# Biases of the chunk products: copied into PSUM by ScalarE instead of added by two-row products

## The chip, the cores and the metric

The kernel runs on the eight cores of one Trainium2 chip, each core on its own 2048 tokens of the prompt and 16 of the 128 sample rows, with no exchange between cores. The metric is the device time of the slowest core in microseconds. Engines are named as in the profile: PE (TensorE, matrix products), DVE (VectorE), ACT (ScalarE), POOL (GpSimd), SP (SyncE).

## The reference, cut to what matters

Two layers. Each normalises its input, projects it by one matrix into five blocks (`a_in`, `a_gate`, `u`, `v`, `b_gate`, 512 columns each), runs two branches, and adds the output projection to the residual. The branch that matters here mixes positions inside chunks of 128:

```
vn = rmsnorm(v per head) * v_norm_g
s  = einsum('hij,bcjhd->bcihd', tril(w_s), vn) + b_s[:, :, None]     # bias by head and position i
b_out = u * s * silu(b_gate)
```

The bias `b_s` has one value for each head and position in the chunk, the same for every channel `d` of the head. The other branch pools over 2, 4, 8 and 16 positions. At the end stands a last normalisation.

## The kernel before

The 2048 tokens of a core are worked in groups of 512 (`GT`, four chunks, `TPG`). An item is one group in one layer; the order of the eight items is groups 0 and 1 in layer 0, groups 0 and 1 in layer 1, then the same for groups 2 and 3. `run_item(n)` writes out by hand the order of the instructions of an item, and every engine runs its own list in that order; waits are on semaphores between the lists. There is no planner. `hooks_of(n)` puts extra work at named places (`at("bg")`): the sample rows in items 1 to 5, the preparation of `wsT` and of the biases in item 0.

An item goes through these products on PE: `v` for four tiles (`proj_tm`, line 547), `a_in`, `a_gate`, `b_gate` with the four `pool_mm` between (line 1027), then `pool_mm(3)` and `u_mm(0)`; then the four bias products (`bias_mm`, line 1056), and in turn `chunk_mm(0)`, `chunk_mm(1)`, `u_mm(1)`, `chunk_mm(2)`, `u_mm(2)`, `chunk_mm(3)`, `u_mm(3)` (chunk products on line 1065); then the output projection (line 1098). The outputs are transposed against the tokens: partitions hold channels of a head, columns hold tokens. So the bias varies along the columns and is the same on all partitions.

`bias_mm` writes it as a product over two rows: the left operand is `ones` (two rows of ones), the right one `bias2`, whose two rows are the bias rounded to bf16 and the rest of it, also in bf16. The four heads take their rows from partitions 0, 32, 64 and 96, and write four PSUM banks. The chunk products add onto these (`start=False`). `bias2` is made by `prep_bias` in the head of item 0, six DVE instructions on a float tile loaded by SP (`bsr_h`, 128 x 258).

The six float PSUM banks go round in a ring (`bankF`). The four banks of the chunk products were last read by the SiLU of `b_gate` 2, the DVE product of `pool_mm(1)`, the SiLU of `b_gate` 3 and the DVE product of `pool_mm(2)`.

ACT's list around the place: the four SiLU of `b_gate` (line 1037), the three scales of the next item's normalisation (`nrm.scale`, line 504, items 1 to 6), then what `bg` brings: `s_scale` of the sample rows (line 691) in items 1 and 3. In the last item, which has no next one, ACT gets at this place a Sqrt whose purpose is to load its table (line 1074). Later in the list stand the DMA transposes of the scaled rows into `hT` (`norm_dt`) and, in items 2 and 4, of the sample's `ds_s` into `dsT`.

The weights come through the POOL queue, converted from float to bf16 on the way, in the order written down at the start: `x` tiles 1 to 3, the five blocks of `win` of layer 0, `wsk` (mask and `w_s` of layer 0), the first half of `wout`, `x` tiles 4 and 5, the second half of `wout`, `x` tiles 6 and 7, the sample's state, and from item 0's `bg` on the second layer's. Item 0 uses `wout` half by half: four products of tiles with the first half, then with the second.

Of the kernel before, what the change touches and what calls it, by code (L numbers as in the profile page):

```python
# [6 lines left out]
F32 = mybir.dt.float32  # L7
# [19 lines left out]
TPG = 4  # L27
# [121 lines left out]
class Banks:  # L149
    def __init__(self, tensors, tag):  # L150
        self.t = tensors
        self.bufs = [Buf(f"{tag}{i}") for i in range(len(tensors))]
        self.nxt = 0

    def alloc(self):
        i = self.nxt
        self.nxt = (self.nxt + 1) % len(self.t)
        return self.t[i], self.bufs[i]

def build_program():  # L160
    nc = bass.Bass("TRN2", target_bir_lowering=False)
    S = Sched()
# [13 lines left out]
    vng_d = din("vng_h", [2, 128, WB])  # L176
    bsr_d = din("bsr_h", [128, 258])
    wout_d = din("wout_h", [2, 2, 128, 4096])
# [14 lines left out]
    with ExitStack() as es:  # L193
# [3 lines left out]
        def ps(name, shape, dt):  # L197
# [27 lines left out]
        epsb = sb("epsb", [128, 1], F32)  # L225
        ones = sb("ones", [128, 128], BF16)
        bias2 = sb("bias2", [128, 2, 128], BF16)
        ssx = sb("ssx", [128, 96], F32)
# [34 lines left out]
        yd = d_sb[:, :, :].rearrange("p g t -> p (g t)").bitcast(F32)  # L263
        bsf = g_bc[:, 0:256]
        m01 = g_bc[:, 256:258]
        bhif = Tt[:, 0, 0:256]
        bhi = hb[:, 1, 0:256]
        blo = hb[:, 2, 0:256]

# [6 lines left out]
        ALIAS = {  # L276
            "bhif": ["T0"], "bhi": ["hb1"], "blo": ["hb2"], "mixTs": ["hTs"], "bsf": ["g_bc2"],
            "vnf": ["vnf_q0", "vnf_q1", "vnf_q2", "vnf_q3"],
# [72 lines left out]
        for t in range(1, 4):  # L351
            load_tile(t, eng=POOL)
        ldma(g_bc[:, 0:258], bsr_d[:, :], buf("bsf"))
        load_win(0, C_V)
# [5 lines left out]
        load_win(0, C_U)  # L360
        stage(stg[:, 0:640], wsk_d[:, 0:640], [buf("mask"), buf("wsf0")], eng=POOL)
        load_wout(0, (0,))
        load_tile(4, eng=POOL)
# [17 lines left out]
        S.emit(DVE, lambda h: h.memset(mix[:, 0, :], 0.0), writes=[buf("mix0")])  # L381
        S.emit(DVE, lambda h: h.memset(ones[:, :], 1.0), writes=[buf("ones")])
        S.emit(DVE, lambda h: h.memset(ss4[:, :, :], 0.0), writes=[buf("ss4")])
# [6 lines left out]
        def prep_ws(l):  # L390
            stage_ops.append(S.emit(DVE, lambda h: h.tensor_tensor(
                out=wsT[:, l, :, :], in0=wsf[l], in1=mask.unsqueeze(1).broadcast_to([128, 4, 128]), op=ALU.mult),
                reads=[buf(f"wsf{l}"), buf("mask")], writes=[buf(f"wsT{l}")]))

        def prep_bias():
            bb = buf("bsf")
            S.emit(DVE, lambda h: h.tensor_copy(out=bhi, in_=bsf), reads=[bb], writes=[buf("bhi")])
            S.emit(DVE, lambda h: h.tensor_copy(out=bhif, in_=bhi), reads=[buf("bhi")], writes=[buf("bhif")])
            S.emit(DVE, lambda h: h.tensor_tensor(out=bsf, in0=bsf, in1=bhif, op=ALU.subtract),
                   reads=[bb, buf("bhif")], writes=[bb])  # L400
            S.emit(DVE, lambda h: h.tensor_copy(out=blo, in_=bsf), reads=[bb], writes=[buf("blo")])
            S.emit(DVE, lambda h: h.tensor_scalar(out=bhif, in0=bhi, scalar1=m01[:, 0:1], scalar2=None, op0=ALU.mult),
                   reads=[buf("bhi"), bb, buf("blo")], writes=[buf("bhif")])
            S.emit(DVE, lambda h: h.scalar_tensor_tensor(out=bias2[:, :, :].rearrange("p l i -> p (l i)"), in0=blo,
                                                         scalar=m01[:, 1:2], in1=bhif, op0=ALU.mult, op1=ALU.add),
                   reads=[buf("blo"), buf("bhif"), bb], writes=[buf("bias2")])

# [156 lines left out]
        def colmm(l, lhsT, jobs, reads, tbank=False):  # L564

            if tbank:
                pt, pfb = bankT.alloc()
                pf = pt[:, :].bitcast(F32)
            else:
                pf, pfb = bankF.alloc()  # L570

            def f(h):
                r = None
                for k in range(8):
                    for q, rhs in enumerate(jobs):
                        w = rhs(k)
                        r = h.matmul(out=pf[Q[q], 0:w.shape[-1]], lhsT=lhsT(k), rhs=w, start=(k == 0), stop=(k == 7))  # L577
                return r
            S.emit(PE, f, reads=reads, writes=[pfb])
            return pf, pfb  # L580
# [184 lines left out]
        def s_pool(l):  # L765
            pP, pPb = bankF.alloc()

            def f_pl(h):
                r = None
                for g in range(4):  # L770
                    r = h.matmul(out=pP[0:NS, g * 128:(g + 1) * 128], lhsT=dsT[:, g, :], rhs=wpool[:, l, g, :],
                                 start=True, stop=True)
                return r
            S.emit(PE, f_pl, reads=[buf("dsT"), buf(f"wpool{l}")], writes=[pPb])
            S.emit(DVE, lambda h: h.tensor_tensor(out=psc_bc, in0=pP[0:NS, :], in1=psc_bc, op=ALU.mult),
                   reads=[pPb, buf("psc_bc")], writes=[buf("psc_bc")])
            S.emit(POOL, lambda h: h.tensor_tensor(out=mixs[:, 0:WA], in0=psc_bc, in1=sga_s, op=ALU.mult),  # L777
                   reads=[buf("psc_bc"), buf("sga_s")], writes=[buf("mixs")], part=True)
# [119 lines left out]
        def hooks_of(n):  # L898

            hk = {}  # L900
            if n in (1, 3):
                l = n // 2
                hk["a"] = [lambda: s_square(l)]
                hk["ag"] = [lambda: s_rstd(l)]
                hk["bg"] = [lambda: s_scale(l)]
                hk["o1"] = [lambda: s_tr(l)]
            if n in (2, 4):
                l = n // 2 - 1
                hk["v"] = [lambda: s_gain(l)]
                hk["ag"] = [lambda: s_proj(l), lambda: s_v(l), lambda: s_a(l), lambda: s_gate(l, 0), lambda: s_gate(l, 1)]  # L910
                hk["bg"] = [lambda: s_u(l), lambda: s_v2(l)]
                hk["h1"] = [s_tr_ds]
                hk["h2"] = [lambda: s_u2(l)]
                if l == 0:
                    hk["v"] += [lambda: load_wout(1, deps=stage_ops)]
                hk["h3"] = [lambda: s_pool(l)]
                hk["o1"] = [lambda: s_mix(l)]
                hk["o3"] = [lambda: s_out(l)]
            if n == 5:
                hk["v"] = [s_final]  # L920
            if n == 0:
                hk["pre"] = [prep_bias]
                hk["bg"] = [lambda: prep_ws(0), load_second]
            if n == 1:
                hk["h0"] = [lambda: prep_ws(1)]
                for j in range(4):
                    hk.setdefault(f"h{j}", []).append(lambda j=j: state_sum(0, 3 - j))
                    hk.setdefault(f"o{j}", []).append(lambda j=j: state_sum(1, 3 - j))
                hk["o3"] += [state_move, prep_end]
            return hk  # L930
# [13 lines left out]
        def run_item(n):  # L944
# [90 lines left out]
            for hh in range(4):  # L1035
# [3 lines left out]
                if hh:  # L1039
                    pool_mm(hh - 1)  # L1040
            if nrm is not None and n > 0:
                for i in range(NHB):
                    nrm.scale(i)
            at("bg")
# [5 lines left out]

            def bias_mm(banks):
                def f(h):
                    r = None
                    for hh in range(4):
                        q = slice(32 * hh, 32 * hh + 2)
                        r = h.matmul(out=banks[hh][0][:, 0:GT].rearrange("p (c i) -> p c i", c=TPG), lhsT=ones[q, :],  # L1056
                                     rhs=bias2[q, l, :].unsqueeze(1).broadcast_to([2, TPG, 128]), start=True, stop=False)
                    return r
                S.emit(PE, f, reads=[buf("bias2"), buf("ones")], writes=[b for _, b in banks])

            def chunk_mm(hh, pf, pfb):
                def f(h):
                    r = None
                    for c in range(TPG):
                        r = h.matmul(out=pf[:, c * 128:(c + 1) * 128], lhsT=vn_sb[:, c, hh * 128:(hh + 1) * 128],  # L1065
                                     rhs=wsT[:, l, hh, :], start=False, stop=(c == TPG - 1))
                    return r
# [9 lines left out]
            u_mm(0)  # L1077
            banks = [bankF.alloc() for _ in range(4)]
            bias_mm(banks)
            chunk_mm(0, *banks[0])  # L1080
# [160 lines left out]
def _consts():  # L1241
    inv = np.zeros((4, 16), dtype=np.float32)
    for g, w in enumerate(WINDOWS):
        for t in range(16):
            inv[g, t] = 1.0 / min(t + 1, w)
    m01 = np.zeros((4, 32, 2), dtype=np.float32)
    m01[:, 0, 0] = m01[:, 1, 1] = 1.0
    ident = np.eye(128, dtype=np.float32)
    mask = np.triu(np.ones((128, 128), dtype=np.float32))
    return ident, np.broadcast_to(inv.reshape(1, 64), (128, 64)), m01, mask  # L1250

# [47 lines left out]
```

How the kernel before makes its waits and increments, by code:

```python
    def run_engine(self, e, h, sems):  # L135
        waited = {}
        for op in self.ops[e]:
            for d in op.deps:
                key, val = d.tok
                if waited.get(key, 0) < val:
                    h.wait_ge(sems[key], val)
                    waited[key] = val
            ins = op.fn(h)
            if op.dma is not None:
                ins.then_inc(sems[op.dma], 16)
            elif op.used:
                ins.then_inc(sems[e], 1)
# [1076 lines left out]
def run_sync(S, h, sems):  # L1224
    waited = {}
    ops = S.ops[SP]
    for n, op in enumerate(ops):
        for d in op.deps:
            key, val = d.tok
            if waited.get(key, 0) < val:
                h.wait_ge(sems[key], val)
                waited[key] = val
        if n == len(ops) - 1:
            break
        ins = op.fn(h)
        if op.dma is not None:
            ins.then_inc(sems[op.dma], 16)
```

## Time and profile before

| what | value |
|---|---|
| median of 3 runs | 446.84 us (446.76 to 447.45) |
| profiled execution, span of the slowest core (core 3) | 445.5 us; the page gives no other time of this execution |
| spans of the eight cores | 442.1 to 445.5 us |
| granted TensorE clock, core 3 | 0.997 of full speed |
| PE busy | 424.4 us (95%) |
| DVE, ACT, POOL busy | 297.7, 176.6, 154.7 us |
| PE instructions of the bias products | 32, in 8 groups of 4 |

The span goes from the first to the last instruction of the core, and the runs' time holds a little more than that. PE's busy time has matrix products only; the loading of their left operands (PEld) lies beside. A product's duration of some 380 ns is its way through the array; products follow one another every 0.22 us. The time line merges instructions of one line: its second number goes from the first start to the last end. The DMA engines are busy at 0.9 or more from about 10 to 100 us.

### The profile page before, as it was taken

Reading aid. Unit: us, or ns where it says so; the run is one execution under the profiler, and the core shown is the slowest. Engines: PE = TensorE matmul, PEld = TensorE weight load, DVE = VectorE, ACT = ScalarE, POOL = GpSimd, SP = SyncE. Lnnn points to the kernel's source line nnn. Section 1 sums busy time; section 2 is a strip of 40 time slices with the busy share of each in tenths; the row PEclk is TensorE's granted clock in tenths of the full one; section 3 lists DMA queues with packets and bytes.
Section 4 is the critical chain, followed back from the end, with each engine's and each line's share of the span. In section 5 each row is a group of like instructions: output and inputs, shape, how many; then the busy total and the mean of one; then the engine's idle time right before and its main releaser. Section 6 shows DMA issues by size and latency. Waiting matters only on the chain.

```text
span 445.5 us, 7755 instructions; the slowest of 8 cores (442.1 to 445.5 us)
## 1 busy us (share of the span) xinstructions
PE 424.4 (95%) x2335; PEld 195.6 (44%) x2335; DVE 297.7 (67%) x637; ACT 176.6 (40%) x298; POOL 154.7 (35%) x250
## 2 busy tenths in 40 slices
PE   2888999999999999999999999999999999999993
PEld 1433445444444444444444444444444444444442
DVE  1766646676985687966587666777657655877654
ACT  2434144374123834348233761137312561343235
POOL 8454001710035453751047282082003410462042
PEclk9999999999999999999999999999999999999998
DMA  6999999991709915730548005000060004330013
GB/s 199 177 172 167 213 244 221 177 164 24 99 7 160 160 28 128 224 109 2 60 126 285 8 9 97 1 30 3 3 96 1 2 0 59 89 137 28 1 48 141
DMA packets 36120, 43.43 MB, mean 97 GB/s; under 512 B 27448, under 2 KB 28112, under 8 KB 34512
## 3 DMA queue, kind: packets, MB, share of 16 engines
q0 software_dynamic: 4288, 20.45, 24.3%
q1 hardware_dynamic: 5296, 14.88, 10.8%
q10 hardware_dynamic: 26496, 7.62, 9.8%
q8 instruction: 19, 0.31, 0.3%
q14 instruction: 21, 0.17, 0.1%
HBM read 42.19 MB, written 10.09 MB: 117 GB/s over the span
## 4 chain that ended last, share of the span: by engine, by line
PE 88%; DMA 6%; POOL 2%; issue 1%; DVE 1%; ACT 1%; POOLq 0%; another core or an unknown queue 0%; ACTq 0%; DVEq 0%
PE pF L547 59%; PE pF L1098 23%; DMA win<-win_h 6%; PE pF L1065 2%; PE pF L1027 2%; PE pT L577 1%; POOL win L324 1%; PE pF L577 1%; PE pF L1056 1%; POOL hT L871 1%; PE pT L514 0%; POOL xg L311 0%; POOLq L1202 0%; ACT hT L887 0%
## 5 line engine op out<-in xcount | busy, mean ns | idle before, releaser
L547 PE MATMUL pF<-hT,win 128*128 128x512 bf16 x1024 | 231.3, 379 | 2.8 <-DMA win<-win_h 1.9
L547 PEld LDWEIGHTS pF<-hT,win 128*128 128x128 bf16 x1024 | 98.6, 98 | 118.8 <-issue 5.5
L1098 PE MATMUL pF<-wout,mix 128*128 128x512 bf16 (+1 forms) x520 | 112.5, 376 | 1.1 <-DMA wout<-wout_h 0.9
L1098 PEld LDWEIGHTS pF<-wout,mix 128*128 128x128 bf16 x520 | 50.4, 98 | 60.7 <-issue 2.6
L1107 DVE TENSOR_TENSOR xg<-pF,xg 128x512 f32<-128x512 f32 (+1 forms) x65 | 43.3, 679 | 33.5 <-PE pF L1098 33.1
L455 POOL TENSOR_SCALAR ssx<-ssx 128x1 f32<-128x1 f32 (+3 forms) x24 | 14.6, 607 | 135.7 <-ACT vscr L492 127.7
L547 PE MATMUL pF<-win,hT 128*128 128x512 bf16 x256 | 56.9, 379 | 0.1
L492 ACT ACTIVATE vscr<-xg 128x1024 bf16<-128x1024 f32 x40 | 42.2, 1056 | 33.5 <-DVE xg L1107 20.4
L504 ACT ACTIVATE hb<-xg,ssx 128x1024 bf16<-128x1024 f32 x28 | 30.7, 1141 | 58.8 <-POOL smpb L777 19.4
L633 ACT ACTIVATE vscr<-pF 128x512 f32<-128x512 f32 x32 | 19.1, 597 | 69.3 <-PE pF L547 56.4
L455 POOL TENSOR_SCALAR ss<-ss 128x4 f32<-128x4 f32 (+1 forms) x34 | 9.5, 281 | 94.6 <-DVE ss L636 94.0
L1030 DVE SCALAR_TENSOR_TENSOR mix<-pF,cpk,mix 128x512 bf16<-128x512 f32 x32 | 23.5, 748 | 24.9 <-PE pF L1027 24.9
L1002 ACT COPY a_sb<-pF 128x512 f32<-128x512 f32 x32 | 18.5, 586 | 51.2 <-DVE a_sb L590 25.1
L456 POOL TENSOR_TENSOR ss<-ss,nhalf 128x4 f32<-128x4 f32 (+1 forms) x34 | 36.1, 1061 | 5.0
L547 PEld LDWEIGHTS pF<-win,hT 128*128 128x128 bf16 x256 | 24.7, 98 | 29.8 <-issue 1.0
L648 DVE SCALAR_TENSOR_TENSOR vn_sb<-pF,ss,vg_bc 128x128 bf16<-128x128 f32 x120 | 33.7, 344 | 5.9 <-POOL ss L456 5.6
L1047 DVE TENSOR_TENSOR mix<-pF,mix 128x512 bf16<-128x512 f32 x32 | 22.1, 692 | 15.5 <-PE pF L547 15.1
L610 DVE TENSOR_TENSOR Tt<-Tt 128x512 f32<-128x512 f32 (+3 forms) x40 | 27.9, 697 | 4.2
L636 DVE TENSOR_REDUCE ss<-vscr 128x4 f32<-128x512 f32 x32 | 21.8, 681 | 12.6 <-ACT vscr L633 12.6
L1037 ACT ACTIVATE mix<-pF 128x512 bf16<-128x512 f32 x32 | 18.6, 596 | 25.5 <-PE pF L547 25.4
L619 DVE SCALAR_TENSOR_TENSOR d_sb<-hb,a_sb 128x512 bf16<-128x512 f32 x8 | 5.5, 693 | 26.1 <-POOL halo L617 26.1
L1069 DVE TENSOR_TENSOR mix<-pF,mix 128x512 bf16<-128x512 f32 x32 | 21.2, 685 | 1.0
(113 smaller groups left out, 335.9 us busy)
## 6 DMA issues: line engine op xcount, KB each, us to landing
win<-win_h POOLq DMA_DIRECT2D x8, 1024.0 KB, 48.2
y<-xg SPq DMA_DIRECT2D x12, 512.0 KB, 3.0
xg<-x SPq DMA_DIRECT2D x9, 512.0 KB, 5.1
wout<-wout_h POOLq DMA_DIRECT2D x4, 1024.0 KB, 33.8
xg<-x POOLq DMA_DIRECT2D x7, 512.0 KB, 47.5
win<-win_h POOLq DMA_DIRECT2D x4, 256.0 KB, 12.8
win<-win_h POOLq DMA_DIRECT2D x2, 512.0 KB, 20.2
wout<-stp_h POOLq DMA_DIRECT2D x2, 480.0 KB, 58.1
```

The costliest lines, as they stand in the source:

```text
L455: S.emit(POOL, lambda h: h.tensor_scalar(out=out, in0=ms, scalar1=EPS, scalar2=None, op0=ALU.add), reads=rd, writes=wr)
L456: S.emit(POOL, lambda h: h.tensor_tensor(out=out, in0=out, in1=expo, op=ALU.pow), reads=wr + [buf("nhalf")], writes=wr)
L492: S.emit(ACT, lambda h: h.activation(out=junk[:, 0:D], in_=xa, func=AF.Square, scale=RD, accum_out=ssx[:, c:c + 1]), reads=[xbuf(self.G, i ...
L504: S.emit(ACT, lambda h: h.activation(out=hb[:, i % NHB, :], in_=xa, func=AF.Copy, scale=rsx[:, c:c + 1]), reads=[xbuf(self.G, i), buf(f"rs ...
L547: r = h.matmul(out=out_ap, lhsT=lhsT(k), rhs=rhs(k), start=(k == 0), stop=(k == 7))
L610: S.emit(PENG, lambda h, dst=dst, src=src, c0=c_from, sh=shift: h.tensor_tensor(out=dst[:, c0:AW], in0=src[:, c0:AW], in1=src[:, c0 - sh:A ...
L636: S.emit(DVE, lambda h: h.tensor_reduce(out=ss4[0:nparts, c, :], in_=sq.rearrange("p (h d) -> p h d", h=4), axis=AX.X, op=ALU.add), reads= ...
L648: r = h.scalar_tensor_tensor(out=out[:, s], in0=pf[0:nparts, s], scalar=rs4[0:nparts, c, hh:hh + 1], in1=vg_bc[0:nparts, l, s], op0=ALU.mu ...
L1030: S.emit(DVE, lambda h: h.scalar_tensor_tensor(out=mix[:, g, :], in0=pf[:, 0:GT], scalar=psc[:, l, g, :], in1=mix[:, g, :], op0=ALU.mult, ...
L1047: S.emit(DVE, lambda h: h.tensor_tensor(out=mix[:, 4 + hh, :], in0=pf[:, 0:GT], in1=mix[:, 4 + hh, :], op=ALU.mult), reads=[pfb, buf(f"mix ...
L1098: r = h.matmul(out=pf[:, 0:w], lhsT=mix[:, k, i * 128:(i + 1) * 128], rhs=wout[l][:, hf, k, c0:c0 + w], start=(k == 0), stop=(k == 7))
L1107: S.emit(DVE, lambda h: h.tensor_tensor(out=xa, in0=pf[:, 0:c.stop - c.start], in1=xa, op=ALU.add), reads=[pfb, xbuf(G, i, c)], writes=[xb ...
```

## The change

The biases come as one row of 1024 floats (`bs_h`: two layers, four heads, 128 positions) and are loaded onto all 128 partitions as a float tile `bs_bc`, by a broadcast DMA of 128 times 4 KB in the POOL queue, after `wsk` and before the first half of `wout`. In each item ACT copies the bias of each head, repeated for the four chunks, into that head's PSUM bank (`seed`), and the chunk products add onto it. The bias products, `ones`, `bias2`, `prep_bias` and the load of `bsr_h` on SP are gone. The three `nrm.scale` of ACT move from before `at("bg")` to behind the four copies. `alloc` notes whether a bank was written over its whole width by products, and `alloc_seeded` asserts it. The scratch for the POOL queue's descriptors is set to 8192.

```diff
class Banks:
+        self.full = [False] * len(tensors)
...
-    def alloc(self):
+    def alloc(self, full=True):
         i = self.nxt
         self.nxt = (self.nxt + 1) % len(self.t)
+        self.full[i] = full
         return self.t[i], self.bufs[i]
 
+    def alloc_seeded(self):
+        assert self.full[self.nxt]
+        return self.alloc()
...
-    nc = bass.Bass("TRN2", target_bir_lowering=False)
+    nc = bass.Bass("TRN2", target_bir_lowering=False, dynamic_dma_scratch_size=8192)
...
-    bsr_d = din("bsr_h", [128, 258])
+    bs_d = din("bs_h", [1, 1024])
...
-        ones = sb("ones", [128, 128], BF16)
-        bias2 = sb("bias2", [128, 2, 128], BF16)
+        bs_bc = sb("bs_bc", [128, 2, 4, 128], F32)
...
         for t in range(1, 4):
             load_tile(t, eng=POOL)
-        ldma(g_bc[:, 0:258], bsr_d[:, :], buf("bsf"))
         load_win(0, C_V)
...
         stage(stg[:, 0:640], wsk_d[:, 0:640], [buf("mask"), buf("wsf0")], eng=POOL)
+        ldma(bs_bc[:, :, :, :].rearrange("p l h i -> p (l h i)"), bc(bs_d[0:1, :]), buf("bs_bc"), eng=POOL)
         load_wout(0, (0,))
...
-        S.emit(DVE, lambda h: h.memset(ones[:, :], 1.0), writes=[buf("ones")])
...
-        def prep_bias():
...
-                hk["pre"] = [prep_bias]
...
-            if nrm is not None and n > 0:
-                for i in range(NHB):
-                    nrm.scale(i)
             at("bg")
...
-            def bias_mm(banks):
...
-                S.emit(PE, f, reads=[buf("bias2"), buf("ones")], writes=[b for _, b in banks])
+            def seed(hh, pf, pfb):
+                S.emit(ACT, lambda h: h.copy(out=pf[:, 0:GT].rearrange("p (c i) -> p c i", c=TPG),
+                                             in_=bs_bc[:, l, hh, :].unsqueeze(1).broadcast_to([128, TPG, 128])),
+                       reads=[buf("bs_bc")], writes=[pfb])
...
                         r = h.matmul(out=pf[:, c * 128:(c + 1) * 128], lhsT=vn_sb[:, c, hh * 128:(hh + 1) * 128],
-                                     rhs=wsT[:, l, hh, :], start=False, stop=(c == TPG - 1))
+                                     rhs=wsT[:, l, hh, :], start=False, stop=(c == TPG - 1), skip_group_check=True)
...
             u_mm(0)
-            banks = [bankF.alloc() for _ in range(4)]
-            bias_mm(banks)
+            banks = [bankF.alloc_seeded() for _ in range(4)]
+            for hh in range(4):
+                seed(hh, *banks[hh])
+            if nrm is not None and n > 0:
+                for i in range(NHB):
+                    nrm.scale(i)
             chunk_mm(0, *banks[0])
```

## Rows read from the trace of the kernel before

**Rows 1.** Page, part 4: the chain that ended last, shares by engine.

```profile
PE 88%; DMA 6%; POOL 2%; issue 1%; DVE 1%; ACT 1%; POOLq 0%; another core or an unknown queue 0%; ACTq 0%; DVEq 0%
```

**Rows 2.** Waits of PE: line, releaser, us in total, times, longest.

```profile
PE pF L547 <- DMA win<-win_h: 1.9, 2, 1.7
...
PE pF L1098 <- DMA wout<-wout_h: 0.9, 1, 0.9
```

**Rows 3.** Time line of PE in item 1: start, us, instructions (first start to last end).

```profile
103.29 1.89 PE L547 MATMUL pF<-hT,win 128*128 128x512 bf16 x8
105.11 0.39 PE L1056 MATMUL pF<-bias,ones 2*128 2x512 bf16 x4
105.44 0.62 PE L1065 MATMUL pF<-wsT,vn_sb 128*128 128x128 bf16 x8
105.89 1.89 PE L547 MATMUL pF<-hT,win 128*128 128x512 bf16 x8
```

**Rows 4.** Groups by line and form, ACT: busy us, mean ns, idle before.

```profile
L1002 ACT COPY a_sb<-pF 128x512 f32<-128x512 f32 x32 | 18.5, 586 | 51.2 <-DVE a_sb L590 25.1 <-PE pF L547 14.5 <-POOL a_sb L590 8.8
...
L887 ACT ACTIVATE hT<-hT,ssx 128x512 f32<-128x512 f32 x3 | 2.1, 712 | 0.2 <-DVE ssx L865 0.2
...
L830 ACT ACTIVATE vscr<-xg 128x256 bf16<-128x256 f32 x2 | 0.8, 416 | 0.6 <-DVE xg L1107 0.5
```

**Rows 5.** Time line of ACT in item 1.

```profile
103.12 0.60 ACT L1037 ACTIVATE mix<-pF 128x512 bf16<-128x512 f32 x1 [1.35 <-PE pF L547]
103.61 3.22 ACT L504 ACTIVATE hb<-xg,ssx 128x1024 bf16<-128x1024 f32 x3
106.85 1.15 ACT L691 ACTIVATE smpb<-smp,ssx 16x1024 bf16<-16x1024 f32 x1
```

**Rows 6.** Chain that ended last, item 0: start, us, what.

```profile
65.71 0.14 issue
```

**Rows 7.** Time line of ACT in item 2.

```profile
156.09 3.21 ACT L504 ACTIVATE hb<-xg,ssx 128x1024 bf16<-128x1024 f32 x3
160.14 1.55 ACTq L672 DMA_TRANSPOSE dsT<-smpb  x1
```

**Rows 8.** Chain that ended last, item 2: start, us, what.

```profile
158.32 0.33 PE pF L1056 x4
...
164.82 0.32 PE pF L771 x4
```

**Rows 9.** DMA issue at 160.14: count, median us from issue to landing.

```profile
dsT<-smpb ACTq DMA_TRANSPOSE x1, 2.7
```

**Rows 10.** Time line of all engines in item 7.

```profile
416.50 1.28 ACT L1074 ACT_TABLE_LOAD   x1
417.79 0.20 ACT L1074 ACTIVATE fix_t<-epsb 128x1 f32<-128x1 f32 x1
...
418.66 1.89 PE L547 MATMUL pF<-hT,win 128*128 128x512 bf16 x8
```

**Rows 11.** Time line of POOL, issues in the head.

```profile
9.15 0.87 POOL L305 DMA_DIRECT2D wout<-wsk_h  x1
...
10.53 1.07 POOL L311 DMA_DIRECT2D xg<-x  x2
```

**Rows 12.** DMA issues at 9.15, 10.53 and 11.06, one by one: KB, us to landing.

```profile
wout<-wsk_h POOLq DMA_DIRECT2D x1, 320.0 KB, 41.3
...
xg<-x POOLq DMA_DIRECT2D x1, 512.0 KB, 47.5
...
xg<-x POOLq DMA_DIRECT2D x1, 512.0 KB, 48.2
```

**Rows 13.** DMA issues of `bsr` at 1.52 and of `fng` at 132.59.

```profile
g_bc<-bsr_h SPq DMA_DIRECT2D x1, 129.0 KB, 6.7
...
g_bc<-fng SPq DMA_DIRECT2D x1, 512.0 KB, 8.5
```

More of the change, by code:

```diff
@@ L263, in build_program @@
         yd = d_sb[:, :, :].rearrange("p g t -> p (g t)").bitcast(F32)
[L264 to L268, printed above, removed]
         pT = [ps(f"pT{i}", [128, D], BF16) for i in range(2)]
@@ L276, in build_program @@
         ALIAS = {
-            "bhif": ["T0"], "bhi": ["hb1"], "blo": ["hb2"], "mixTs": ["hTs"], "bsf": ["g_bc2"],
+            "mixTs": ["hTs"],
             "vnf": ["vnf_q0", "vnf_q1", "vnf_q2", "vnf_q3"],
@@ L393, in prep_ws @@
                 reads=[buf(f"wsf{l}"), buf("mask")], writes=[buf(f"wsT{l}")]))
-        def prep_bias():
[L396 to L406, printed above, removed]
         def state_sum(l, g):
@@ L569, in colmm @@
             else:
-                pf, pfb = bankF.alloc()
+                pf, pfb = bankF.alloc(full=False)
             def f(h):
@@ L765, in s_pool @@
         def s_pool(l):
-            pP, pPb = bankF.alloc()
+            pP, pPb = bankF.alloc(full=False)
             def f_pl(h):
@@ L1049, in u_mm @@
                        reads=[pfb, buf(f"mix{4 + hh}")], writes=[buf(f"mix{4 + hh}")])
-            def bias_mm(banks):
[L1052 to L1058, printed above, removed]
-                S.emit(PE, f, reads=[buf("bias2"), buf("ones")], writes=[b for _, b in banks])
+            def seed(hh, pf, pfb):
+                S.emit(ACT, lambda h: h.copy(out=pf[:, 0:GT].rearrange("p (c i) -> p c i", c=TPG),
+                                             in_=bs_bc[:, l, hh, :].unsqueeze(1).broadcast_to([128, TPG, 128])),
+                       reads=[buf("bs_bc")], writes=[pfb])
             def chunk_mm(hh, pf, pfb):
@@ L1245, in _consts @@
             inv[g, t] = 1.0 / min(t + 1, w)
-    m01 = np.zeros((4, 32, 2), dtype=np.float32)
-    m01[:, 0, 0] = m01[:, 1, 1] = 1.0
     ident = np.eye(128, dtype=np.float32)
     mask = np.triu(np.ones((128, 128), dtype=np.float32))
-    return ident, np.broadcast_to(inv.reshape(1, 64), (128, 64)), m01, mask
+    return ident, np.broadcast_to(inv.reshape(1, 64), (128, 64)), mask
 def kernel(x_prompt, x_sample, state_pool, norm_g, w_in, w_pool, pool_scale, v_norm_g, w_s, b_s, w_out,
@@ L1257 @@
                   w_s=f(w_s), b_s=f(b_s), w_out=f(w_out), fng=f(final_norm_g).reshape(1, D))
-    ident, inv, m01, mask = _consts()
+    ident, inv, mask = _consts()
     shared["c_ident"] = ident
@@ L1268 @@
          shared["pool_scale"].reshape(2, 4, 128).transpose(2, 0, 1).reshape(128, 8), inv], axis=1))
-    bsr = np.zeros((4, 32, 258), dtype=np.float32)
-    bsr[:, 0:2, 0:256] = shared["b_s"].transpose(1, 0, 2).reshape(4, 1, 256)
-    bsr[:, :, 256:258] = m01
-    shared["bsr_h"] = bsr.reshape(128, 258)
+    shared["bs_h"] = shared["b_s"].reshape(1, 1024)
     w_s = shared.pop("w_s")
```

## The prediction

> **What bounds the kernel now.** I read the page first, with the chain of work that ended last. TensorE (PE) holds 88% of that chain and DMA 6% [rows 1], so what shortens or delays PE's own stream reaches the end. Then the waits of PE: after the warm-up they are for weights, 1.7 us for a block of the first layer's `win` and 0.9 us for the second half of `wout` in item 0 [rows 2]. From item 1 to the final output product PE shows no wait in that list; so there nothing can absorb a new one, and a removed piece is gained in full. The third view is the time line of PE and ScalarE (ACT) around the bias products, the fourth the DMA issues of the head with their landings. The profiled span is 445.5 us and the median of the runs 446.84; some 1.3 us lie around the span, and I take the change of the span as the change of the median.
>
> **What the removed products cost.** In item 1 the eight products of `u_mm(0)` start at 103.29, the four bias products at 105.11, the first chunk product at 105.44, and `u_mm(1)` at 105.89 [rows 3]. Eight such products take 1.73 us from start to start (the later `u_mm` of the same item do), so without the bias products the first chunk product could start at 105.02: 0.42 us saved for each item. The eight chunk products between 105.44 and 105.89 take 0.45, four of them 0.22.
>
> **What the four copies cost.** The page has no ACT instruction that writes a PSUM bank. Nearest is `a_sb`'s COPY of the same shape and type out of PSUM, 586 ns; an SBUF to SBUF Copy with a scale from a tile takes 712 ns; half the columns take 0.42 us [rows 4]. I take 0.59, as the same operation, with ends 0.42 and 0.72. In a row of ACT instructions the next starts before the first ends: SiLU starts at 103.12, lasts 0.60, and the next starts at 103.61 [rows 5], so 0.10 is overlapped and the copies start 0.49 apart. From the end of a releaser to PE's start I take 0.14 us, the step from the landing of `wout` to PE's product [rows 6]. `u_mm(1)` stands behind the second chunk group on PE, so what counts is the end of the second copy: its end, plus 0.14, plus 0.22.
>
> Items 2, 4, 5 and 6. ACT has nothing between the last SiLU and the copies except what now stands behind them. In item 2 the scales start at 156.09 [rows 7]; the copies would start there and the second would end at 157.2, while PE reached its bias products at 158.3 [rows 8]. The banks were last read by two SiLU of the same queue and by two DVE products on `pF` before them. So nothing waits, and each item gains 0.42: -1.68 together. The three scales (3.2 us) and, behind them on ACT's queue, the transposes start 2.0 us later. The transposes into `hT` wait for PE's last `u_mm` anyway. The tightest is `dsT` in items 2 and 4: issued at 160.14 it landed after 2.7 us [rows 7, 9]; behind the copies the scales end at 161.3, it lands at 164.0, and PE wants it at 164.82 less 0.42 [rows 8]. It is hidden by 0.4 us; should that fail, each tenth costs a tenth, twice.
>
> Items 1 and 3. Here `s_scale` of the sample rows stands at the place `bg`. Before, it came behind the three scales (106.85 [rows 5]); now the scales move past it, and the copies with them, so it is first: 103.61 plus 1.15 less 0.10, and the first copy starts at 104.66. The second ends at 104.66 + 0.49 + 0.59 = 105.74; `u_mm(1)` starts at 105.74 + 0.14 + 0.22 = 106.10 against 105.89. The item loses 0.21 instead of gaining 0.42: +0.42 for both.
>
> Item 7. With no next item, ACT gets a Sqrt to load its table at this place: load from 416.50 to 417.78, Sqrt 417.79 to 417.99 [rows 10]. The copies stand behind it: the first starts at 418.0, the second ends at 419.08, `u_mm(1)` starts at 419.44 against 418.66. That is +0.78, and it goes to the end, since the output products follow.
>
> By the Trainium skill ("ScalarE: Activation LUTs", What ACT_TABLE_LOAD costs) a switch of the table is the load of about 1283 ns and a drain of about 1380. The load's length agrees with the trace, but ACT's next instruction starts 0.01 us after the load's end [rows 10], so no drain stands where the copies would wait for it. By the page the item would lose 1.38 more; the sum goes by the row.
>
> **Item 0 and the loads.** The bias rows for all partitions are a new load of 512 KB in the GpSimd (POOL) queue, between `wsk` and the first half of `wout`. In this stretch landings follow one another in the order of issue: the queue is the limit. `wsk` lands at 9.15 + 41.3 = 50.4; `x` tiles 4 and 5 (512 KB in 4 KB rows, the same shape as the new load) land at 58.0 and, issued half of 1.07 us later, at 59.3 [rows 11, 12]; the second `wout` half at 65.71 [rows 6]. So such a load takes 1.2 to 1.3 us; I take 1.34, a little above, since 128 reads of one row of HBM are not shown here free of other traffic. The other end: `fng`, the same broadcast, took 8.5 us from issue to landing beside two large copies; a load of 129 KB in short rows took 6.7 in the full head [rows 13]. The dear end is so several us, with little weight. What goes is that load of 129 KB, `bsr`, in front of all weights: a quarter of 512 KB, so 0.34 by bytes, up to 0.6 for its short rows, and nothing at the least.
>
> PE waits for the second `wout` half already (0.9 us [rows 2]), so its landing sets when item 0 goes on: 1.34 - 0.34 = +1.0 us. The 0.42 of item 0 disappears in this wait, which grows. The copies of item 0 wait for the bias load itself, at about 51.4; that delays `u_mm(1)` by some 0.7 us, still ahead of the `wout` wait and hidden by it. Behind these copies on ACT stands the square of `x` tile 4, which lands later. The load's issue costs POOL half a microsecond, with landings over 40 us away. The six DVE casts and one memset of the head end before PE's wait for weights; nothing is taken for them. Nor for the smaller descriptor scratch: the issues follow without gaps [rows 11], and POOL's first normalising work comes much later.
>
> **The sum.** +1.0 (loads) + 0.42 (items 1, 3) - 1.68 (items 2, 4, 5, 6) + 0.78 (item 7) = +0.5 us: 447.3. With copies of 0.42 us it is -0.3, with 0.72 and no overlap +1.6.
>
> **Rivals.**
> The load is hidden. If the new load finds room in the queue, item 0 gets only the earlier weights, -0.34: the total is -0.34 + 0.42 - 1.68 + 0.78 = -0.8, 446.0; with the quicker copies too, 445.3. For it: PE waits only 0.9 us at `wout`, so on a core with less wait part of the load is covered. Against: landings stand in a row behind each other.
> The broadcast is slow. If 128 reads of one row take 3 us in place of 1.34, +2.2 in all, 449.0. For it: `fng`'s 8.5 us. Against: two other copies shared those engines. It decides as soon as the load takes over 1.8 us.
> The copies are long. At 0.72 us without overlap, 448.4; this hits items 1, 3 and 7 alone, because ACT has over a microsecond in the others.
> A drain behind the table load. If ACT stayed shut 1.38 us after the load, 448.7. Against: the Sqrt that follows at once. The Trainium skill has it (page and section above).
>
> **How the numbers follow.** A measurement of this kernel tells 0.2%, 0.9 us, from no change. My sum 0.53, load hidden 0.18, slow broadcast 0.15, long copies 0.10, drain 0.04. Faster by over 0.2% (under 445.9) is near half of the hidden load and a corner of the sum with quick copies: 0.17. Slower (over 447.7) is the last three and a fifth of the sum: 0.38. Within: 0.45. The likeliest alone has 446.4 to 448.2; with the others the range is 445.5 to 449.0.
>
> **What would show it.** After: no bias products, a step from `u_mm(0)` to the chunk product without gap in items 2, 4, 5, 6; PE waits for ACT's copies of about 0.4 and 0.3 us before the first two chunk groups of items 1 and 3, and 0.9 and 0.3 in item 7; the wait at `wout` in item 0 grown to about 2 us, some of it moved to the chunk products; the landing of `wout` about 1 us later. It is wrong if `wout` lands no later, or if the new load needs over 1.8 us, or if PE waits for copies in items 2, 4, 5, 6.

## The result, and the profile after

The changed kernel takes 450.21 us in the median of 6 runs (449.66 to 450.69) beside 447.32 us of the kernel before: ratio 1.0057, 95% interval 1.0045 to 1.0070. By the ratio that is 2.5 us slower, where +0.5 was forecast; the range ended at 449.0, and the time lies above it. The ratio leaves out the one slow run of before (533.16 us); by the plain medians the loss is 2.9 us.

The page of the changed kernel, its own execution (slowest core 2, span 448.7 us against 445.5): first the parts that answer to [rows 1].

```profile
span 448.7 us, 7706 instructions; the slowest of 8 cores (446.3 to 448.7 us)
...
PE 419.8 (94%) x2260; PEld 195.9 (44%) x2303; DVE 295.3 (66%) x630; ACT 193.4 (43%) x330; POOL 155.4 (35%) x251
...
PE 79%; DMA 11%; ACT 3%; issue 3%; POOL 2%; DVE 1%; POOLq 0%; another core or an unknown queue 0%; ACTq 0%; DVEq 0%
```

PE is busy 4.6 us less than the 424.4 of before (75 records fewer for 32 products that went, so a part of it is records that this trace lacks), and the span is 3.2 us longer, in these two executions: the work went, waits came. In the chain DMA goes from 6% to 11%. PE's waits, answering to [rows 2] (line, releaser, us in total, times, longest):

```profile
PE pF L535 <- DMA win<-win_h: 3.9, 4, 2.7
PE pF L1044 <- ACT pF L1036: 2.9, 4, 1.5
PE pF L1081 <- DMA wout<-wout_h: 2.6, 2, 1.5
```

Two rows matter. The wait for `wout` was 0.9 once, and is 2.6 in two pieces. The chunk products (now L1044) wait for ACT's copies four times. Where these stand shows the time line of PE in item 0:

```profile
48.90 1.89 PE L535 MATMUL pF<-hT,win 128*128 128x512 bf16 x8
52.31 0.90 PE L1044 MATMUL pF<-wsT,vn_sb 128*128 128x128 bf16 x8 [1.52 <-ACT pF L1036]
53.05 1.89 PE L535 MATMUL pF<-hT,win 128*128 128x512 bf16 x7
...
60.31 1.89 PE L1081 MATMUL pF<-wout,mix 128*128 128x512 bf16 x8 [1.47 <-DMA wout<-wout_h]
```

1.5 of the 2.9 us are item 0's wait for the bias load; the other three are items 1, 3 and 7. The first half of `wout`, for which PE did not wait before, is late too. The issues of POOL and their landings, answering to [rows 11, 12] (a landing is the start of the issue plus its last number):

```profile
9.27 1.52 POOL L307 DMA_DIRECT2D wout<-wsk_h  x1
9.80 1.52 POOL L307 DMA_DIRECT2D bs_bc<-bs_h  x1
10.82 1.04 POOL L326 DMA_DIRECT2D wout<-wout_h  x1
...
12.88 1.03 POOL L326 DMA_DIRECT2D wout<-wout_h  x1
```

```profile
wout<-wsk_h POOLq DMA_DIRECT2D x1, 320.0 KB, 39.0
...
bs_bc<-bs_h POOLq DMA_DIRECT2D x1, 512.0 KB, 41.6
...
wout<-wout_h POOLq DMA_DIRECT2D x1, 1024.0 KB, 49.3
...
wout<-wout_h POOLq DMA_DIRECT2D x1, 1024.0 KB, 55.5
```

`wsk` lands at 48.3, the bias tile at 51.4, the halves of `wout` at 60.1 and 68.4. The new load lands 3.1 us after its forerunner, where a tile of `x` of the same bytes took 1.2 to 1.3 [rows 12], and the second half of `wout` comes 20.1 us after `wsk`.

Now the later items. ACT in item 1, answering to [rows 5], and PE, answering to [rows 3]:

```profile
106.32 0.60 ACT L1024 ACTIVATE mix<-pF 128x512 bf16<-128x512 f32 x1 [1.34 <-PE pF L535]
...
106.94 1.15 ACT L679 ACTIVATE smpb<-smp,ssx 16x1024 bf16<-16x1024 f32 x1
108.00 2.12 ACT L1036 COPY pF<-bs_bc 128x512 f32<-128x512 f32 x4
...
108.71 0.90 PE L1044 MATMUL pF<-wsT,vn_sb 128*128 128x128 bf16 x8 [0.33 <-ACT pF L1036]
...
109.44 0.81 PE L535 MATMUL pF<-hT,win 128*128 128x512 bf16 x3
```

`s_scale` stands before the copies, PE waits 0.33 us before the first chunk product and again inside the group: the eight take 0.90 us there and 0.61 in item 2, where nothing waits. (The last row counts only the first three of its eight products.) From the SiLU to `u_mm(1)` 3.12 us against 2.77 before. In item 2 the copies follow the SiLU (ACT), and the eight chunk products follow `u_mm(0)` without a wait (PE), answering to [rows 7, 8]:

```profile
159.64 2.14 ACT L1036 COPY pF<-bs_bc 128x512 f32<-128x512 f32 x4
...
159.98 1.89 PE L535 MATMUL pF<-hT,win 128*128 128x512 bf16 x8 [0.16 <-issue]
...
161.70 0.61 PE L1044 MATMUL pF<-wsT,vn_sb 128*128 128x128 bf16 x8
```

Item 7 again has a wait, behind the table load, answering to [rows 10]:

```profile
418.67 1.28 ACT L1053 ACT_TABLE_LOAD   x1
419.96 0.20 ACT L1053 ACTIVATE fix_t<-epsb 128x1 f32<-128x1 f32 x1
420.07 2.13 ACT L1036 COPY pF<-bs_bc 128x512 f32<-128x512 f32 x4
...
420.79 0.90 PE L1044 MATMUL pF<-wsT,vn_sb 128*128 128x128 bf16 x8 [0.68 <-ACT pF L1036]
```

To set the two traces against each other item by item I take the stretch from the start of ACT's last SiLU of `b_gate` to the start of DVE's product behind `u_mm(3)`: everything that the change touches after the head lies in it, and what lies between two such stretches is equal in both traces within 0.02 us.

| item | before | after | difference | forecast |
|---|---|---|---|---|
| 1 | 9.22 | 9.58 | +0.36 | +0.21 |
| 2 | 10.20 | 9.77 | -0.43 | -0.42 |
| 3 | 8.75 | 9.09 | +0.34 | +0.21 |
| 4 | 10.20 | 9.77 | -0.43 | -0.42 |
| 5 | 8.75 | 8.31 | -0.44 | -0.42 |
| 6 | 8.74 | 8.31 | -0.43 | -0.42 |
| 7 | 8.75 | 9.44 | +0.69 | +0.78 |
| sum | | | -0.34 | -0.48 |

So the items came out almost as forecast, and are even a small gain. The whole loss is ahead of them: the last SiLU of item 1 starts at 106.32 against 103.12 [rows 5], 3.2 us later. It is there already where ACT takes up `x` tile 6, the first load behind the second half of `wout`; the first of these lines is from before, the second from after:

```profile
67.14 1.06 ACT L492 ACTIVATE vscr<-xg 128x1024 bf16<-128x1024 f32 x1 [3.10 <-DMA xg<-x]
...
70.34 1.06 ACT L480 ACTIVATE vscr<-xg 128x1024 bf16<-128x1024 f32 x1 [3.00 <-DMA xg<-x]
```

The stretch at the end, from item 7 to the last store, adds 0.3 in this execution.

### The profile page after: what moved, and what is told of

Read it like the earlier page. It is cut to its first block, busy times and chain, and to the rows that moved or that the text cites. A ratio compares the mean times of both kernels' runs of the same rounds, so it can differ in the third digit from the quotient of the medians.

```text
span 448.7 us, 7706 instructions; the slowest of 8 cores (446.3 to 448.7 us)
## 1 busy us (share of the span) xinstructions
PE 419.8 (94%) x2260; PEld 195.9 (44%) x2303; DVE 295.3 (66%) x630; ACT 193.4 (43%) x330; POOL 155.4 (35%) x251
## 4 chain that ended last, share of the span: by engine, by line
PE 79%; DMA 11%; ACT 3%; issue 3%; POOL 2%; DVE 1%; POOLq 0%; another core or an unknown queue 0%; ACTq 0%; DVEq 0%
PE pF L535 51%; PE pF L1081 23%; DMA wout<-wout_h 11%; PE pF L1044 2%; POOL win L326 1%; PE pF L1014 1%; PE pT L565 1%; ACT vscr L480 1%; ACT mix L995 1%; PE pF L565 1%; PE pT L502 0%; POOL xg L313 0%; POOLq L1185 0%; ACT pF L1036 0%; DVE mix L1017 0%
## 5 line engine op out<-in xcount | busy, mean ns | idle before, releaser
L443 POOL TENSOR_SCALAR ssx<-ssx 128x1 f32<-128x1 f32 (+3 forms) x24 | 12.4, 517 | 141.0 <-ACT vscr L480 133.1
L480 ACT ACTIVATE vscr<-xg 128x1024 bf16<-128x1024 f32 x40 | 42.3, 1057 | 33.1 <-DVE xg L1090 22.0
L989 ACT COPY a_sb<-pF 128x512 f32<-128x512 f32 x32 | 18.5, 586 | 51.3 <-DVE a_sb L578 22.3
L636 DVE SCALAR_TENSOR_TENSOR vn_sb<-pF,ss,vg_bc 128x128 bf16<-128x128 f32 x120 | 33.7, 344 | 6.1 <-POOL ss L444 5.5
```

The source lines that it names most:

```text
L443: S.emit(POOL, lambda h: h.tensor_scalar(out=out, in0=ms, scalar1=EPS, scalar2=None, op0=ALU.add), reads=rd, writes=wr)
L480: S.emit(ACT, lambda h: h.activation(out=junk[:, 0:D], in_=xa, func=AF.Square, scale=RD, accum_out=ssx[:, c:c + 1]), reads=[xbuf(self.G, i ...
L636: r = h.scalar_tensor_tensor(out=out[:, s], in0=pf[0:nparts, s], scalar=rs4[0:nparts, c, hh:hh + 1], in1=vg_bc[0:nparts, l, s], op0=ALU.mu ...
```

## The experiments

All ratios are to the kernel before, run beside them; e1 to e4, e5 to e7 and e8 to e11 ran together, each group on a chip of its own, so that differences between groups are differences of ratios. The fourth column is the distance from the landing of `wsk` to that of the second half of `wout`, the mean over the eight cores of the profiled execution, from each core's two issues and their times to landing; it tells the head's load apart from chance in what lies before.

| kernel | ratio | 95% interval | `wsk` to `wout`, us |
|---|---|---|---|
| before | 1 | | 15.6 |
| changed | 1.0057 | 1.0045 to 1.0070 | 19.0 |
| e1_scratch | 0.9989 | 0.9976 to 1.0002 | 16.1 |
| e2_rows | 1.0018 | 1.0003 to 1.0033 | 17.3 |
| e3_load | 1.0079 | 1.0056 to 1.0102 | 18.5 |
| e4_order | 0.9973 | 0.9957 to 0.9990 | 18.6 |
| e5_rows_order | 0.9958 | 0.9944 to 0.9972 | 17.5 |
| e6_onchip | 0.9941 | 0.9922 to 0.9960 | 16.1 |
| e7_own | 1.0042 | 1.0023 to 1.0060 | 17.3 |
| e8_one_row (as e4) | 0.9992 | 0.9978 to 1.0006 | 18.1 |
| e9_16_rows | 0.9977 | 0.9961 to 0.9993 | 17.6 |
| e10_128_rows (as e5) | 0.9965 | 0.9951 to 0.9979 | 17.3 |
| e11_no_load (as e6) | 0.9929 | 0.9908 to 0.9950 | 15.8 |

Three theories stood for the head. A: any 512 KB at this place cost that much. B: the broadcast, 128 reads of one row, is what is dear. C: the smaller descriptor scratch slows POOL's queue.

**e1_scratch**: the scratch alone.

```diff
 # before
-    nc = bass.Bass("TRN2", target_bir_lowering=False)
+    nc = bass.Bass("TRN2", target_bir_lowering=False, dynamic_dma_scratch_size=8192)
```

> The kernel before with the smaller descriptor scratch (8192) alone. Theory A (the new load itself is dear) and theory B (the broadcast from one row is what is dear): the same as before, within 0.9 us, second half of wout landing some 15.6 us after wsk as before. Theory C (the smaller scratch slows the POOL queue): slower by 1.5 to 3 us, with longer distances between the landings of the weights.

0.9989, with 1 inside the interval, and 16.1 us from `wsk` to `wout`, half a microsecond more than before in one profile each. C falls.

**e3_load**: the load alone; its tile is read by nobody, and the biases still come from the two-row products.

```diff
 # e1_scratch
         stage(stg[:, 0:640], wsk_d[:, 0:640], [buf("mask"), buf("wsf0")], eng=POOL)
+        ldma(bs_bc[:, :], bc(bs_d[0:1, :]), buf("bs_bc"), eng=POOL)
         load_wout(0, (0,))
```

> The kernel before, with its bias products, plus the smaller scratch and the new broadcast load that nobody reads. Theories A and B: slower than before by 3 to 3.5 us (450.5), all of it in the head, items 1 to 7 as before; if the removed load of bsr was worth what the prediction took (0.34 us), the head is that much later than in the changed kernel. Theory C: as e1 or a little more.

1.0079, so 3.5 us slower, all of it in the head: the stretch of item 1 is 9.22 us, of item 2 10.20, of item 7 8.74, within 0.01 of before. PE's waits from 40 us on (e3_load):

```profile
PE pF L1101 <- DMA wout<-wout_h: 3.9, 2, 2.1
PE pT L517 <- ACT hb L507: 1.1, 1, 1.1
```

The load alone makes the loss, also where no copy waits for it. `bsr` is still loaded here. The third block of `win` lands at 33.8 us in the mean over the cores in e3, 33.5 before and 33.7 in e1, all with `bsr`, and at 33.6 without it in the changed kernel, 33.1 to 33.7 in e2, e4, e5 and e7: there the load that went was worth 0.1 us of landing, if anything. It was worth more at first (without it the first piece of `win` lands at 13.5 in the mean over these kernels and cores, with it at 14.0), but what it gave is gone before item 0's `wout`.

**e2_rows**: the same bytes from 128 rows.

```diff
 # changed kernel
-    bs_d = din("bs_h", [1, 1024])
+    bs_d = din("bs_h", [128, 1024])
...
-        ldma(bs_bc[...], bc(bs_d[0:1, :]), buf("bs_bc"), eng=POOL)
+        ldma(bs_bc[...], bs_d[:, :], buf("bs_bc"), eng=POOL)
```

> The changed kernel with the bias row laid out 128 times in HBM, so that each partition reads its own 4 KB. Theory B (128 reads of one row are dear): the load takes 1.2 to 1.6 us after wsk instead of 3.1, the second half of wout lands some 2 us earlier, the time falls by 1.5 to 2 us to about 448.4. Theory A (any 512 KB at this place cost that much) and theory C: no change, 450.2, the load still at about 3 us.

1.0018: 1.7 us under the changed kernel, and 17.3 us from `wsk` to `wout`. The slowest core of e2_rows, issues and landings:

```profile
9.45 0.56 POOL L307 DMA_DIRECT2D wout<-wsk_h  x1
9.99 0.56 POOL L307 DMA_DIRECT2D bs_bc<-bs_h  x1
```

```profile
wout<-wsk_h POOLq DMA_DIRECT2D x1, 320.0 KB, 39.4
...
bs_bc<-bs_h POOLq DMA_DIRECT2D x1, 512.0 KB, 40.1
```

The tile lands 1.2 us after `wsk` (50.1 against 48.9), like a tile of `x`; in the mean over the cores it is 1.8, against 3.0 in the changed kernel. B holds and A falls: with rows of its own the load adds 1.7 us to the distance, near the 1.34 that the prediction took; from one row it adds twice that.

The packet records of the profiled executions show it at the single packet. The load is 128 packets of 4 KB in every kernel that has it. From one row a packet took 297 ns in the mean (267 to 315 in the four kernels with this load), from 128 rows 204 (202 to 207 in three), and the 4 KB packets of the `x` tiles behind it 196 to 208. So it is the packets that take longer, not more of them that have to go. Nor is it POOL's issues, longer in the changed kernel (1.52 us in its row above, 0.56 here): they end by about 16 us in every kernel, and the landings come at 50. Spread evenly over the 16 engines the 93 ns more make 0.7 us; what the rest of the 1.2 us between the two loads is was not tried.

**e4_order**: the two instructions of ACT put behind the copies.

```diff
 # changed kernel
-            if nx is None:
-                S.emit(ACT, ... func=AF.Sqrt ...)
             pool_mm(3)
             u_mm(0)
             banks = [bankF.alloc_seeded() for _ in range(4)]
             for hh in range(4):
                 seed(hh, *banks[hh])
+            if nx is None:
+                S.emit(ACT, ... func=AF.Sqrt ...)
             if nrm is not None and n > 0:
                 for i in range(NHB):
                     nrm.scale(i)
+            at("sd")
...
-                hk["bg"] = [lambda: s_scale(l)]
+                hk["sd"] = [lambda: s_scale(l)]
```

> The changed kernel with s_scale (items 1, 3) and the Sqrt with its table load (item 7) behind the four copies on ACT. If the losses of these three items are only the order on ACT, each of the three gains 0.43 us against before in place of losing 0.34, 0.36 and 0.69: 2.7 us in all, 447.5. If the copies are late for another reason (banks, the bias tile), no change.

0.9973, 3.8 us under the changed kernel (2.7 expected; the distance in the head was also shorter, 18.6 us against 19.0). In a second run beside others the same kernel gave 0.9992 (e8). What the order is worth is read from the stretches: items 1, 3 and 7 take 8.82, 8.31 and 8.31 us, each 0.4 under before. ACT and PE in item 1 of e4_order:

```profile
106.06 0.60 ACT L1024 ACTIVATE mix<-pF 128x512 bf16<-128x512 f32 x1 [1.34 <-PE pF L535]
106.56 2.14 ACT L1036 COPY pF<-bs_bc 128x512 f32<-128x512 f32 x4
108.63 3.22 ACT L492 ACTIVATE hb<-xg,ssx 128x1024 bf16<-128x1024 f32 x3
111.88 1.15 ACT L679 ACTIVATE smpb<-smp,ssx 16x1024 bf16<-16x1024 f32 x1
```

```profile
106.23 1.89 PE L535 MATMUL pF<-hT,win 128*128 128x512 bf16 x8
107.96 0.61 PE L1044 MATMUL pF<-wsT,vn_sb 128*128 128x128 bf16 x8
```

The copies now follow the SiLU at once, and PE goes from `u_mm(0)` to the chunk products without a wait. The loss of the three items was ACT's order, and nothing later takes its place.

**e5_rows_order**: the edits of e2_rows and e4_order together.

> Both repairs together: the bias laid out 128 times in HBM, and s_scale and the Sqrt behind the copies on ACT. If head and items add up (theory B for the head, order on ACT for items 1, 3 and 7): -1.75 us from the rows and -2.7 from the order against the changed kernel, so some 2 us under before, 445.8 beside 447.9. If a new wait takes the place of one of them, it is no better than the order alone (446.7).

0.9958, 1.9 us under before, as expected.

**e7_own**: 16 copies of the row, each read by eight neighbouring partitions.

```diff
 # changed kernel
-    bs_d = din("bs_h", [1, 1024])
+    bs_d = din("bs_h", [16, 1024])
...
-        ldma(bs_bc[...], bc(bs_d[0:1, :]), buf("bs_bc"), eng=POOL)
+        ldma(bs_bc[...], bs_d[:, :].unsqueeze(1).broadcast_to([16, 8, 1024]), buf("bs_bc"), eng=POOL)
```

> The changed kernel with 16 copies of the bias row in HBM, each read by eight neighbouring partitions. If the broadcast is dear because all DMA engines read one row at the same time, the load is as cheap as with 128 rows (wsk to second half of wout 17.3 us, time 1.75 us under the changed kernel). If it is dear because a row is read again and again at all, it stays at 18.5 to 19 us and at the changed kernel's time.

The distance is that of 128 rows, 17.3 us. The time, 1.0042, is only 0.7 us under the changed kernel, where 1.75 was expected; it lies between one row and 128 rows, and its interval overlaps both; in this execution `wsk` itself landed 0.6 us later in the mean than in the changed kernel. Not settled, so one row, 16 and 128 rows and no load were set side by side, with ACT's order repaired in all four.

**e6_onchip** and the four side by side. e6 keeps `bsr`, `prep_bias`, `ones` and `bias2`, has no 512 KB load, and makes the tile in item 0, behind the `a_gate` products:

```diff
 # e4_order; the load of bs_h out, bsr_h, ones, bias2 and prep_bias as before
+        def make_bias():
+            banks = [bankF.alloc(full=False) for _ in range(4)]
+            def f(h):
+                for hh in range(4):
+                    q = slice(32 * hh, 32 * hh + 2)
+                    r = h.matmul(out=banks[hh][0][:, 0:256].rearrange("p (l i) -> p l i", l=2), lhsT=ones[q, :],
+                                 rhs=bias2[q, :, :], start=True, stop=True)
+                return r
+            S.emit(PE, f, reads=[buf("bias2"), buf("ones")], writes=[x for _, x in banks])
+            for hh in range(4):
+                S.emit(ACT, lambda h, hh=hh: h.copy(out=bs_bc[:, :, hh, :], in_=banks[hh][0][:, 0:256]...),
+                       reads=[banks[hh][1]], writes=[buf("bs_bc")])
...
+                hk["ag"] = [make_bias]
```

> The order on ACT repaired, and no 512 KB load: the two-row bias of before (bsr, prep_bias) is multiplied out once in item 0 into four banks and copied by ACT into the float tile, which the eight items' copies then read. If the load is all that the head loses: wsk to second half of wout back at 15.6 us, each of items 1 to 7 gains 0.43, 3.0 us under before, 444.9 beside 447.9. If the copies or the banks cost something in the head besides the load, less than 2 us under before.

> The order on ACT repaired, the load still from one row; beside the next three on one chip. If the one-row load is what costs: the slowest of the three loads here, second half of wout some 18.6 us after wsk, about 1 us under before.

> The same with 16 copies of the row, one for eight partitions each. If reading one row from all engines at once is what costs: like 128 rows, 1.2 to 1.8 us under the one-row kernel beside it and 17.4 us from wsk to wout. If repeating a row at all costs: like the one-row kernel.

> The same with 128 copies. If the number of distinct rows is what matters: 1.2 to 1.8 us under the one-row kernel beside it, 17.4 us from wsk to wout. If any load of 512 KB costs the same: no better than one row.

> The same without the load, the bias tile made once from the two-row products: 16 us from wsk to wout, another 1.3 us under the 128-row kernel if a plain load costs its own length, and the fastest of the four and of all; if 128 rows are hidden anyway, the same as 128 rows.

e6 gave 0.9941, 2.6 us under before (3.0 expected), and 0.9929 when it ran beside the others (e11). The four stand in the order of theory B: 0.9992 from one row, 0.9977 from 16, 0.9965 from 128, 0.9929 without the load; of 447.4 us these are 0.4, 1.0, 1.6 and 3.2 us under before. Intervals of neighbours in this list overlap or nearly touch; those of one row and of no load lie well apart, and those of one row and of 128 rows just overlap. 16 rows came out 0.7 us under one row (1.2 to 1.8 expected for all-at-once reading), 128 rows 1.2, and one row itself 0.4 under before where about 1 was expected. The distances averaged over the kernels of each kind are 18.6 us from one row (4 kernels), 17.5 from 16 (2), 17.4 from 128 (3), 15.9 without the load (4): the load costs 2.6 us, 1.5 and 1.4 (from the means before rounding). The times, the distances and the packets agree that one row is the dearest. What 16 rows are worth stays open. In the distances they do nearly what 128 do, as if all reading one row at once were the cause. But the tile itself lands 2.6, 2.0 and 1.6 us after `wsk` in the means of the three kinds, and the 4 KB packets took 297, 268 and 204 ns, so that the packets of 16 rows are nearer to one row: reading by eight neighbours is not free either. PE shows no wait at all after 95 us on the slowest core of e11_no_load, and before it waits for loads only these two:

```profile
PE pF L572 <- DMA win<-win_h: 2.3, 2, 1.6
...
PE pF L1121 <- DMA wout<-wout_h: 0.6, 1, 0.6
```

## Why the prediction was wrong

- **The products' saving** of 0.42 us was right: 0.43 to 0.44 in items 2, 4, 5 and 6.
- **The price of a copy** was right. The page after has `L1036 ACT COPY pF<-bs_bc`, 32 times, from 568 to 592 ns with a median of 587, against the 0.59 taken from COPY out of PSUM [rows 4]. The ends 0.42 and 0.72 were far off it.
- **`s_scale` before the copies** was seen, at +0.21, and the items lost 0.36 and 0.34. `s_scale` started 0.62 us after the SiLU, not 0.49; the rest of the chain came out within 0.02 us. Why it started later than [rows 5] let expect was not tried.
- **The table load** was seen, at +0.78, and cost 0.69. The copy starts 0.11 us after the Sqrt's start, at 420.07, and not at its end. There is no drain: the Sqrt starts at 419.96, as the load ends.
- **The step that failed is the load's price in the head**, "+1.34", with "-0.34" for `bsr`. It held the 512 KB for a load like a tile of `x`, and said that a broadcast from one row was "not shown here free of other traffic"; it took the plain load's figure all the same, and gave the slow broadcast 0.15. Measured as means over cores and kernels, the load costs 2.6 us of landing from one row and 1.4 from 128, and `bsr` gives back 0.1 or nothing. That makes +2.5 where +1.0 stood. With 128 rows, a load of the kind that the sum had assumed, the whole change came out at +0.8 us (e2_rows, interval 0.1 to 1.5), near the forecast of +0.5. In the two profiled executions the second half of `wout` lands at 68.41 in the chain of the slowest core, against 65.71 [rows 6], 2.7 later. The other 0.5 of the 3.2 us came behind it: `x` tile 6 landed 1.8 us after the `wout` half (13.40 + 56.8 = 70.2), before 1.3 after it (12.08 + 54.9 = 67.0), so 3.2 later, and PE waited for a normalised tile (0.6 us for ACT's scale in its list of waits).
- **The rival "the broadcast is slow"** is what happened, with its mechanism, its deciding point (over 1.8 us) and nearly its price (3 us in place of 1.34; 2.6 by the means, 3.1 on the slowest core). Its total of +2.2 lies 0.3 under the measured +2.5; the range ended at this rival's own figure and left it no room. `fng` in [rows 13], 8.5 us from issue to landing, was the row of the same form, and was set aside because other copies ran beside it. The trace of before had more: SP's nine loads of `x` tiles of the same bytes landed after 3.6 to 6.1 us, and the 4 KB packets of `fng` took 408 ns in the mean over the cores, those of SP's later `x` tiles 198. The other copies may have a part in the 408.
- In item 0 the copies' wait was 1.5 us instead of 0.7, and the first half of `wout` became late as well. Both are covered by the second half, as said. "The load is hidden" is refuted by e3, the long copies by the 587 ns, the drain by the table row.
- The chance of "slower", 0.38, is 0.40 by its own terms (0.15 + 0.10 + 0.04 and a fifth of 0.53).

## What to carry to other kernels

Where a stretch is bound by the DMA queue, as the head is here, a new load costs its own length on the critical engine even though nothing near it waits for it (e3); price it by a row of the same access form: here a broadcast from one row cost 1.2 us more of landing than the same bytes from 128 rows. Constants that every partition needs came cheaper here from a small load and one product over two rows than from 512 KB: with ACT's order repaired, the change gains 0.6 to 0.7% without the load, about 0.4% with the load from 128 rows, and 0.1 to 0.3% from one row. And when an engine takes over work that another waits for, go through its list of instructions at every variant of the place: three of seven items had an instruction ahead of the copies that could as well stand behind them.

## What the runs showed of the hardware that I had not expected

128 reads of 4 KB from one row took a queue that was full anyway some 2.6 us, 128 reads from 128 rows or from 16 rows 1.4 to 1.5; a single such packet took 297 ns in the mean from one row, 268 from 16 and 204 from 128. In the changed kernel the first half of `wout` took 8.6 us from the landing of the bias tile (51.4 to 60.1) on the slowest core, where before it took 6.3 from the landing of `wsk`; a mean over the cores gives 7.0 and 6.1. ACT writes a PSUM bank from a float tile in the 0.59 us that it needs for reading one. The smaller descriptor scratch made no difference that the runs tell.
